# Start-up loads of an eight-core encoder kernel reordered, and one term of its host-side scheduling model scaled

### What does this kernel compute?

```python
def trunk_layer(x, lp, pos0, past):
    h = rmsnorm(x, lp['g_mix'])
    z = h @ lp['w_in']                                # width 2048
    q, k, v, c_b, c_c, c_h, g_u, g_v, p_in = jnp.split(z, split_points(), axis=-1)
    # attention over a window (rope on q, k), short conv, gMLP (layernorm of g_v), pooling
    o = concat[o_attn, o_conv, o_gmlp, o_pool]
    x = x + o @ lp['w_out']
    up = rmsnorm(x, lp['g_ffn']) @ lp['w_up']         # width 2 x 2816
    up, ffn_state = causal_dwconv(up, ffn_past, lp['ffn_conv_w'])
    gate, val = jnp.split(up, 2, axis=-1)
    return x + (jax.nn.silu(gate) * val) @ lp['w_down']

# prompt: past = None; sample: past = cached k and v, conv, pool and FFN rows
# y = rmsnorm(x, g_final) at the end of both layers
```

### What was edited?

The loads at the start are reordered, and one duration of the scheduling model is changed.

- The sample's input (`x_s`) and its cached states (`st_m`) no longer wait for the last of unit 0's transposes.
- The first three weight tiles (`wsM`) now wait for the fourth of those eight transposes (`gate0`).
- The column constants `colt` are loaded after the rope tables instead of ahead of unit 0's input, and `bct` (1 MB: the rows of the gMLP norm and of the final norm) after the first projection. Both now have their true size in the model.
- In stage M, the modelled duration of a DVE operation of 200 or more elements that reads no PSUM is multiplied by 1.35. This changes no instruction, only the order that the scheduler picks.

```diff
@@ emit
             gate = []
+            gate0 = []
@@ V
                 d = base + (0.02 if psum else 0.0) + n / 960.0
+                if n >= 200 and not psum and S.stage and S.stage[0] == "M":
+                    d *= 1.35
@@ setup
             setup_load("ident", ident[:], ident_d)
-            setup_load("colt", colt[:], colt_d)
...
-            V(lambda e: e.tensor_scalar(out=sv_[:, :, 1], in0=sv_[:, :, 0], scalar1=-1.0, scalar2=None, op0=ALU.mult), ["colt"], ["colt"], 8, "ts")
             def late_setup():
-                setup_load("bct", bct[:], bc_d)
@@ wload
-                    S.dma("pool", lambda e: e.dma_start(out=t[:, 0:n], in_=src[idx]), semk, writes=[key], nbytes=n * 128 * 4, after=gate if kind != "m" or fs >= 0 else ())
+                    S.dma("pool", lambda e: e.dma_start(out=t[:, 0:n], in_=src[idx]), semk, writes=[key], nbytes=n * 128 * 4, after=gate if kind != "m" or fs >= 0 else gate0)
@@ load_unit
-                                  f"d_io{si}", writes=[sk], nbytes=nt * 2048, after=gate)
+                                  f"d_io{si}", writes=[sk], nbytes=nt * 2048)
...
+                            if un["i"] == 0 and tb == 1 and half == 1:
+                                gate0.append(len(S.ops) - 1)
@@ stage_M
                     load_unit(un)
-                    if not cnt.get("setup"):
-                        cnt["setup"] = 1
-                        late_setup()
...
+                if not cnt.get("setup"):
+                    cnt["setup"] = 1
+                    S.dma("sp", lambda e: e.dma_start(out=colt[:], in_=colt_d), "d_colt", writes=["colt"], nbytes=188000)
+                    V(lambda e: e.tensor_scalar(out=sv_[:, :, 1], in0=sv_[:, :, 0], scalar1=-1.0, scalar2=None, op0=ALU.mult), ["colt"], ["colt"], 8, "ts")
+                    late_setup()
                 for sg in segs:
                     if sg["s"]:
                         si = ring("io", 3)
-                        S.dma("sp", lambda e, si=si: e.dma_start(out=io[si][:, 0:512], in_=st_m[l]), f"d_io{si}", writes=[("io", si)], nbytes=262144, after=gate)
+                        S.dma("sp", lambda e, si=si: e.dma_start(out=io[si][:, 0:512], in_=st_m[l]), f"d_io{si}", writes=[("io", si)], nbytes=262144)
@@ stage_M, after the first projection
+                    if cnt["setup"] == 1:
+                        cnt["setup"] = 2
+                        S.dma("sp", lambda e: e.dma_start(out=bct[:], in_=bc_d), "d_bct", writes=["bct"], nbytes=1048576, after=(len(S.ops) - 1,))
```

More of the change, by code:

```diff
@@ L740, in stage_M @@
                     load_unit(un)
-                    if not cnt.get("setup"):
-                        cnt["setup"] = 1
-                        late_setup()
[L744 to L754, removed]
+                for sg in segs:
+                    if not sg["s"]:
+                        t0, n, c0 = sg["t0"], sg["n"], sg["c0"]
+                        S.dma("sp", lambda e, t0=t0, n=n: e.dma_start(out=tabc[:, 0:n], in_=tab_p[0][:, t0:t0 + n]), "d_tabc", writes=["tabc"], nbytes=n * 512, after=gate)
+                        S.dma("sp", lambda e, t0=t0, n=n: e.dma_start(out=tabs[:, 0:n], in_=tab_p[1][:, t0:t0 + n]), "d_tabs", writes=["tabs"], nbytes=n * 512, after=gate)
+                if not cnt.get("setup"):
[3 more added lines that the diff above has]
+                    late_setup()
                 for sg in segs:
```

### Where does the old version spend its time?

How to read it: one execution, slowest core, us unless ns; L and a number is a source line. 1 busy time by engine, 2 the same in 40 slices (tenths; PEclk the granted TensorE clock), 3 DMA queues, 4 the chain that set the end, 5 groups by cost and what they waited for, 6 DMA issues and landing times.

```text
span 3101.3 us, 56698 instructions; the slowest of 8 cores (3086.7 to 3101.3 us)
## 1 busy us (share of the span) xinstructions
PE 2867.9 (92%) x15356; PEld 1326.5 (43%) x15356; DVE 2049.9 (66%) x4480; ACT 1730.5 (56%) x3486; POOL 1324.4 (43%) x1481
## 2 busy tenths in 40 slices
PE   4688999999999999999998999999999999999997
PEld 2344444444444444444444444444444444444443
DVE  3676576775765857586575866667576675858663
ACT  2475464663755547475554746556474645747462
POOL 1276163562543516264351534525163351626352
PEclk8899999999999999999999999999999999999999
DMA  8587846887545444444544534444454544444443
GB/s 195 146 190 177 206 133 156 196 195 198 181 137 171 136 138 150 136 144 131 170 138 138 161 122 143 146 133 137 143 170 135 167 136 138 136 145 135 133 150 117
DMA packets 157020, 473.95 MB, mean 153 GB/s; under 512 B 17880, under 2 KB 20390, under 8 KB 156582
## 3 DMA queue, kind: packets, MB, share of 16 engines
q1 hardware_dynamic: 141990, 422.74, 42.6%
q0 software_dynamic: 14720, 47.59, 9.8%
HBM read 452.71 MB, written 65.12 MB: 167 GB/s over the span
## 4 chain that ended last, share of the span: by engine, by line
PE 63%; DVE 15%; issue 9%; ACT 5%; DMA 4%; POOL 2%; DVEq 0%; SPq 0%; ACTq 0%; POOLq 0%
PE psb L598 62%; DVE cc L586 5%; DVE hnM L586 2%; DMA y_p<-scr 2%; ACT cc L575 1%; ACT L575 1%; DVE scr L586 1%; DVE hnF L586 1%; POOL cc L589 1%; ACT ct L575 1%; DVE scr L583 1%; DMA io<-st_m 1%; PE psb L717 1%; DVE Pn L1003 1%; POOL act L589 1%
## 5 line engine op out<-in xcount | busy, mean ns | idle before, releaser
L598 PE MATMUL psb<-hnF,wsF 128*128 128x512 bf16 x5632 | 1300.9, 382 | 50.8 <-DVE fhalo L592 17.7
L586 DVE SCALAR_TENSOR_TENSOR cc<-psb,coltS,cc 128x510 f32<-128x510 f32 (+3 forms) x1188 | 802.2, 690 | 284.6 <-ACT ct L575 128.6
L598 PEld LDWEIGHTS psb<-hnF,wsF 128*128 128x128 bf16 x5632 | 541.5, 98 | 725.7 <-issue 134.4
L575 ACT ACTIVATE cc<-psb,coltS 128x512 f32<-128x512 f32 (+1 forms) x792 | 495.7, 641 | 311.1 <-PE psb L598 298.0
L598 PE MATMUL psb<-act,wsF 128*128 128x512 bf16 x2816 | 650.6, 381 | 10.4 <-DMA wsF<-wd 2.1
L589 POOL TENSOR_TENSOR cc<-cc,ct 128x511 f32<-128x511 f32 (+1 forms) x396 | 474.9, 1199 | 284.6 <-DVE fhalo L592 92.8
L589 POOL TENSOR_TENSOR act<-cc 128x512 bf16<-128x512 f32 x352 | 470.8, 1342 | 132.5 <-ACT cc L575 77.5
L598 PE MATMUL psb<-hnM,wsM 128*128 128x512 bf16 x1616 | 391.3, 387 | 32.0 <-DVE hnM L586 19.2
L589 POOL TENSOR_TENSOR cc<-cc,hcon 128x4 f32<-128x4 f32 x264 | 57.9, 219 | 848.2 <-DVE fhalo L592 611.8
L598 PEld LDWEIGHTS psb<-act,wsF 128*128 128x128 bf16 x2816 | 264.3, 98 | 325.9 <-issue 36.6
L583 DVE TENSOR_TENSOR xT<-psb,xT 128x512 f32<-128x512 f32 (+1 forms) x288 | 180.3, 634 | 328.9 <-PE psb L598 320.1
(11 more groups left out here) (168 smaller groups left out, 2426.1 us busy)
## 6 DMA issues: line engine op xcount, KB each, us to landing
wsF<-im_u SPq DMA_DIRECT2D x308, 512.0 KB, 3.6
wsM<-im_m SPq DMA_DIRECT2D x168, 512.0 KB, 3.7
wsF<-im_d SPq DMA_DIRECT2D x224, 352.0 KB, 3.0
wsF<-wu POOLq DMA_DIRECT2D x44, 512.0 KB, 8.8
im_u<-wsF SPq DMA_DIRECT2D x44, 512.0 KB, 7.1
y_p<-scr SPq DMA_DIRECT2D x64, 256.0 KB, 3.2
io<-x_p SPq DMA_DIRECT2D x56, 256.0 KB, 4.7
wsF<-wd POOLq DMA_DIRECT2D x32, 352.0 KB, 7.4
```

The source lines that it names most:

```text
L575: S.op("act", lambda e: e.activation(out=out, in_=in_, func=func, **kw), reads=reads, writes=writes, dur=d, tset=tset)
L586: V(lambda e: e.scalar_tensor_tensor(out=out, in0=in0, scalar=scalar, in1=in1, op0=op0, op1=op1), reads, writes, n, "stt", psum)
L598: ins = e.matmul(o, lhsT=l_, rhs=r_, start=st, stop=sp_)
```

### How long did it take before?

| | |
|---|---|
| time, median of 3 runs | 3110.3 us (3103.07 to 3111.13) |
| profiled execution | 3102.8 us, span of its slowest core 3101.3 us |
| spans of the eight cores | 3086.7 to 3101.3 us |
| PE busy | 2867.9 us (92%) |
| DVE, ACT, POOL busy | 2049.9, 1730.5, 1324.4 us (66%, 56%, 43%) |
| PE busy in 0 to 20, 20 to 40, 40 to 60 us | 2.39, 8.75, 11.43 us |
| PE busy in 1000 to 1500 us | 485.00 us of 500 |
| DMA share in 0 to 20, 20 to 40, 40 to 60 us | 0.89, 0.78, 1.00 |

### What happened to the run time?

Change in run time: -1.2%.

| | before | after |
|---|---|---|
| time, the runs compared | 3103.07 to 3111.13 us | 3067.8 and 3069.6 us |
| ratio after / before | | 0.9875, interval 0.9852 to 0.9899 |
| spans of the eight cores, profiled run | 3086.7 to 3101.3 us | 3042.6 to 3066.2 us |
| PE busy | 2867.9 us | 2864.5 us |

The median of all four runs after, 3190.9 us, mixes in two runs in which one die ran at a lower clock; the times compared here leave such runs out, and the core spans compared leave out the cores of such a die.

What follows compares the result with a forecast made beforehand. PE was taken to bound the kernel over the span, but to wait for loads at the start. The terms 10 + 1 + 1 = 12 us took 3110 to 3098 us, range 3079 to 3115 us.

Steps and rivals of the forecast that it cites:

- the first projection: At the start, the sample's transposes hold PE's queue until 49.8 us; loading the sample earlier takes about 10 us off.
- earlier input: At the start, the wait for unit 0's input shrinks by 2 to 4 us; later colt cancels all but 1 us.
- the factor of 1.35: All through the kernel, reordering M with a factor that fits hnM gains 1 us, uncertain by some 10 us.
- lost as the prediction feared: At unit 0's norm, colt and weight tiles land later, so the 3.3 us gap between rst and hnM stays or grows.
- The way to slower: Beside F, M's products for PE are delayed 1.5 us in 16 pairings: 24 us, ending at 3122 us; slower had chance 0.12.

### Why the direction was right and the size wrong

The prediction's sum was 10 us from the first projection, 1 us from earlier input and 1 us from the factor of 1.35, 12 us in all. Measured: 39 us.

- **The main cause is the factor of 1.35 on the modelled DVE durations of stage M.** Put alone into the kernel before, it gives a ratio of 0.9907 (29 us); all the moved loads without it give 0.9999. The median core span says the same: 31 us shorter and 4 us shorter. The step that failed is the term "I expect a small gain, 1 us, with an uncertainty of some 10 us": it was the largest term of the sum, of about 29 us. With the moved loads kept and the factor set to 0.74, 1.0, 1.18, 1.35 and 1.7 the ratios were 1.012, 1.000, 0.992, 0.9875 and 0.978, so it is an effect of its size and no luck.
- **How it acts.** The kernel's order is fixed on the host, and each engine keeps to its queue. Beside F, a product hnM was modelled at 0.73 us and took 1.05 us in the mean, so DVE reached F's own work later than the order assumed, and PE waited, among others, for PSUM banks whose last reader, the copy fhalo (two columns of an up-projection's tile), stood behind M's products. On one core these waits were 24 us before, 7 us after, 8 us with the factor alone and 40 us with the factor 0.74. They are a part of it and no measure of the whole: with the factor on all of M's DVE operations but hnM they were still 18 us, though the core spans fell by 28 of the 31 us, and with 1.7 they were 10 us, though the gain was almost twice that of 1.35. Modelled longer, M's products are given more of DVE's time by the scheduler; that this is what spreads them is read from its rule and from the waits, and no run shows it by itself.
- **Where the time went.** In the second quarter of F's matmuls, PE's idle time over fifteen stages fell from 32 to 7 us; in the fourth it rose from 18 to 32. With the factor alone PE was idle 17 us less, and it was busy 15 us less. Matmul time at the 1.2 GHz level was 86 us before and 69 with the factor alone, and a matmul takes about twice as long there (an up-projection's 418 ns against 220 in the trace before): that accounts for some 8 of the 15 us (half of 17), and the other 7 are unexplained. The changed kernel has 21 us less idle, 5 us less busy, and its first matmul some 5 us sooner, 31 us together; the medians of the cores' spans in the two profiled executions lie 32 us apart (3093 and 3061 us).
- **That the model fitted hnM was the argument, and it was not the reason.** The prediction read off that 1.35 fits hnM (1064 against 747 ns) and took that for worth 1 us. On hnM alone the factor gave 0.9967 with an interval that reaches 1.0003, and core spans 4 us shorter; on all the other operations it gave core spans 28 us shorter. Nor is it that hnM got shorter: its mean of 1.05 us fell to 0.98 us in the changed kernel, but to 0.90 us with the factor 0.74, which is the slowest kernel. And 1.7, which is above the measured mean of most of these operations (hnM: 1.43 times its model), gained most. What should have been asked of the trace was how much PE waited for DVE beside F. That wait was there to read, 24 us for fhalo and 10 for hnM on one core, and it would have made room for a larger term, though not given its size.
- **The first projection, 10 us: the removed stall was real, the gain was not.** The sample's transposes no longer stood in its way, but those of unit 1's input did. Their loads had slipped forward as well, waited 29 us behind the weights, and held the projection's rest until 48.2 us; before it was 50.6. With unit 1's loads held back the projection was done before 40 us and the first M ended at 129.6 us, 8 us sooner. The prediction did not ask what would be next in PE's queue.
- **The earlier input, 2 to 4 us: larger than thought.** The wait fell from 16.6 to 7.0 us and the norm's rst was ready 7.9 us sooner. It was then lost as the prediction feared, though not at colt, which had landed by 14.3 us, but at the memset of wmTS, which held DVE until 33.6 us (34.8 before): the load that it waits for was issued 10 us sooner and came only 1.2 us sooner.
- **The start as a whole gave about nothing.** With the moved loads alone the first M ended 3 us sooner and the time of the slowest core was the same (0.9999, plus or minus 0.0013); the median core span fell by 4 us. PE worked early, then waited, and the granted clock was 0.50 between 20 and 40 us against 0.68 before; over the span 18 us more of its matmul time ran at 1.2 GHz, and PE was 7 us longer busy for 3 us less idle. That this clock is why the lead went is the account that the traces allow; no run took it by itself.
- **The way to slower** (M's products delayed for PE, 1.5 us in each of 16 pairings) did not occur with 1.35. It occurred the other way round: the factor 0.74 made the kernel 1.2% slower.

### What carries over to other kernels?

Where a host-side model fixes the order, a duration in it is a tuning knob with an effect over the whole span: look at how much the bottleneck engine waits for the engine whose duration is changed, over all tiles and not for the largest wait alone, and sweep the number in both directions instead of fitting it to a mean. Scale all the operations that share the engine at that time, not only the one whose misfit is easiest to see. At a start bound by loads, ask what stands next in the queue of the waiting engine once the present stall is gone.

### What did the runs show of the hardware?

The spread of one and the same DVE instruction was larger than expected. In the kernel before, core 1, the 128 products hnM take 0.736 to 1.81 us. Of these, 84 take at most 0.753 us: the 57 beside which no tensor_tensor of GpSimd runs, 7 that began before the one they overlap, and 20 that began in its last 0.2 us. The other 44 take 0.84 us or more, with a median of 1.75 us. In 43 of them a tensor_tensor of GpSimd began first, and in 42 of these hnM ended 0.547 to 0.553 us after it did, whatever was left of it when hnM began. Where hnM began first and the GpSimd operation was of full width, 128x511 or 128x512, that one took 1.63 to 1.82 us in four cases of five; the median of its kind is 1.27 us. The 128 products hnF, of the same shape and the same kinds of inputs, never overlap one and keep to 0.747 us in the mean. The Trainium skill, "SBUF — State Buffer", section "Who interferes with whom", says that a DVE instruction with two SBUF inputs contends with a GpSimd instruction that reads SBUF, calls the port pair that they share an exclusive lock, and says that the order of issue decides who blocks. The trace agrees: hnM has two such inputs, and of two operations that overlap the second is the one that is late. A mean of 1.05 us is thus a mix of 0.75 and mostly 1.75 us, which no single factor describes.
